# A block of tokens prepared in halves, squares added as whole tiles, and a reciprocal root taken by ScalarE, in a bidirectional encoder layer

### What is the reference?

```python
def rmsnorm(x, w):
    xf = x.astype(jnp.float32)
    y = xf * lax.rsqrt(jnp.mean(xf * xf, axis=-1, keepdims=True) + EPS)
    return (y * w.astype(jnp.float32)).astype(x.dtype)
...
        h = rmsnorm(x, norm_w[l])
        proj = jnp.einsum('bsd,de->bse', h, w_in[l])
        u_p = proj[..., OFF_UP:OFF_ZP]
        z_p = proj[..., OFF_ZP:OFF_QKV]
        qkv = proj[..., OFF_QKV:OFF_ZD]
        z_d = proj[..., OFF_ZD:OFF_B]
        b_logit = proj[..., OFF_B:OFF_A].reshape(bsz, s, N_DIRS, N_HEADS)
        a_logit = proj[..., OFF_A:IN_W].reshape(bsz, s, N_DIRS, N_HEADS)
        y_pool = pool_mixer(u_p, pool_w[l], pool_scale[l]) * jax.nn.silu(z_p)
        y_dn = deltanet_mixer(qkv, b_logit, a_logit, conv_w[l], a_log[l], dt_bias[l], head_norm_w[l], z_d)
        y = jnp.einsum('bse,ed->bsd', jnp.concatenate([y_pool, y_dn], axis=-1), w_out[l])
        x = x + y
    return rmsnorm(x, final_norm_w)
```

### Which lines change?

Five things change, all in `stage_first` (line numbers of the new kernel differ a little from those of the old one).

1. Block 0 is loaded in two halves of four feature tiles, with a semaphore each, and squared, scaled, and split in halves. The low part of its first half is made by GpSimd and that of its second half by VectorE.
2. SyncE's order: weight tile 0 and the gate weights are loaded ahead of block 1, the core table behind it, and the clearing of the row tables moves from round 0 to round 2, behind the loads of block 3 and of weight tiles 1 and 2.
3. The common wait for all parameters is gone; each use waits for its own (`consts_in`, `vecs_in`, `gate_in`).
4. `reduce` is two element-wise additions, one of 4 x 260 columns (first half of the squares plus second) and one of 2 x 260, in place of two reductions of 1040 to 260 columns. `norm_sum` adds the remaining two.
5. The reciprocal root is exp(-ln(x)/2): `take_root` is a Ln and an Exp on ScalarE, and VectorE's reciprocal is gone.

Some semaphores are merged, which frees those that the new waits need; outside this stage that only changes the numbers that are waited for.

```diff
-        ss = [sb(f"ss{n}", [P, OW]) for n in range(2)]
+        ss = sb("ss", [P, 2, OW])
...
+        FRONT, BACK = slice(0, KT // 2), slice(KT // 2, KT)
...
                     if b >= NX:
-                        sp.wait_ge(x_ready, b - NX + 1)
+                        sp.wait_ge(x_ready, b - NX + 2)
                         sp.wait_ge(lt_ps, b - NX + 1)
+                    if b == 0:
+                        for half, done in ((FRONT, front_in), (BACK, x_in[0])):
+                            sp.dma_start(ring[0][:, half, :], a["x_state"][0, :, half, :]).then_inc(done, 16)
+                        return
...
                     if r == 0:
                         load_x(2)
+                    if r == 2:
                         sp.wait_ge(constants_set, 2)
...
                 def square(b):
-                    act.wait_ge(*((own_in, 16) if b == OWN_B else (x_in[b % NX], (b // NX + 1) * 16)))
+                    if b:
+                        act.wait_ge(*((own_in, 16) if b == OWN_B else (x_in[b % NX], (b // NX + 1) * 16)))
+                        act.wait_ge(x_red, 2 * b)
                     for half in range(2):
-                        if b:
-                            act.wait_ge(x_red, 2 * b + half - 1)
+                        if b == 0:
+                            act.wait_ge((front_in, x_in[0])[half], 16)
...
                     act.wait_ge(x_ps, b + 1)
+                    w = width(b)
+                    act.activation(root[:, 0:w], X_BANK[:, 0:w], ACT.Ln, bias=eps[:, :], scale=1.0 / D
+                                   ).then_inc(x_root, 1)
+                    act.wait_ge(x_root, 2 * b + 1)
                     if b:
-                        act.wait_ge(x_rstd, b)
-                    w = width(b)
-                    act.activation(root[:, 0:w], X_BANK[:, 0:w], ACT.Sqrt, bias=eps[:, :], scale=1.0 / D
-                                   ).then_inc(x_root, 1)
+                        act.wait_ge(x_ht, b)
+                    act.activation(rstd[:, 0:w], root[:, 0:w], ACT.Exp, scale=-0.5).then_inc(x_root, 1)
...
                 def high(b):
+                    if b == 0:
+                        act.wait_ge(front_ht, 1)
+                        act.activation(sh.x_parts(0)[0][:, FRONT, :], raw(0)[:, FRONT, :], ACT.Copy).then_inc(front_hi, 1)
+                        act.wait_ge(x_ht, 1)
+                        act.activation(sh.x_parts(0)[0][:, BACK, :], raw(0)[:, BACK, :], ACT.Copy).then_inc(x_hi, 1)
+                        return
...
+                    if b == 0:
+                        pool.wait_ge(front_hi, 1)
+                        pool.tensor_tensor(lo[:, FRONT, :], raw(0)[:, FRONT, :], hi[:, FRONT, :].bitcast(F32), ALU.subtract
+                                           ).then_inc(x_ready, 1)
+                        return
...
-                pe.wait_ge(params_in, 64)
+                pe.wait_ge(consts_in, 16)
                 norm_sum(0)
+                pe.wait_ge(gate_in, 32)
...
-                dve.wait_ge(params_in, 64)
-
                 def reduce(b):
-                    for half in range(2):
-                        dve.wait_ge(x_sq, 2 * b + half + 1)
-                        if b:
-                            dve.wait_ge(x_ps, b)
-                        dve.tensor_reduce(ss[half][:, 0:width(b)],
-                                          squares[half][:, :, 0:width(b)].rearrange("p k t -> p t k"), AX.X,
-                                          ALU.add).then_inc(x_red, 1)
+                    w = width(b)
+                    dve.wait_ge(x_sq, 2 * b + 2)
+                    dve.tensor_tensor(squares[0][:, :, 0:w], squares[0][:, :, 0:w], squares[1][:, :, 0:w], ALU.add
+                                      ).then_inc(x_red, 1)
+                    dve.wait_ge(x_red, 2 * b + 1)
+                    if b:
+                        dve.wait_ge(x_ps, b)
+                    dve.tensor_tensor(ss[:, :, 0:w], squares[0][:, 0:2, 0:w], squares[0][:, 2:4, 0:w], ALU.add
+                                      ).then_inc(x_red, 1)
...
-                    dve.wait_ge(x_root, b + 1)
-                    if b:
-                        dve.wait_ge(x_ht, b)
-                    dve.reciprocal(rstd[:, 0:w], root[:, 0:w]).then_inc(x_rstd, 1)
-                    dve.wait_ge(x_rstd, b + 1)
+                    if b == 0:
+                        dve.wait_ge(vecs_in, 16)
+                    dve.wait_ge(x_root, 2 * b + 2)
                     for k in range(KT):
                         last = dve.scalar_tensor_tensor(raw(b)[:, k, :], raw(b)[:, k, :], sh.vec("norm_w", k),
                                                         rstd[:, 0:w], ALU.mult, ALU.mult)
+                        if b == 0 and k == FRONT.stop - 1:
+                            last.then_inc(front_ht, 1)
                     last.then_inc(x_ht, 1)
+                    if b == 0:
+                        hi, lo = sh.x_parts(0)
+                        dve.wait_ge(x_hi, 1)
+                        dve.tensor_tensor(lo[:, BACK, :], raw(0)[:, BACK, :], hi[:, BACK, :].bitcast(F32), ALU.subtract
+                                          ).then_inc(x_ready, 1)
```

### Where does the old version spend its time?

One profiled execution on the slowest core, in us unless ns is written; L12 is line 12 of the kernel. 1 busy time (PEld: TensorE's weight loads), 2 busy tenths in 40 slices (PEclk: granted clock), 3 DMA queues, 4 the chain that ended last, 5 costly groups with the idle time before them and its releaser, 6 DMA issues. The chain is left out here.

```text
span 1136.6 us, 21969 instructions; the slowest of 8 cores (1116.4 to 1136.6 us)
## 1 busy us (share of the span) xinstructions
PE 970.1 (85%) x8110; PEld 905.0 (80%) x8110; DVE 771.9 (68%) x1495; ACT 621.5 (55%) x1421; POOL 504.1 (44%) x713
## 2 busy tenths in 40 slices
PE   0699999979957799998999989999868987899797
PEld 0398888879957798888899878889867987888675
DVE  2889899888835477678777767778755453553584
ACT  2365656445544366566675667586635544433562
POOL 0444343211146345555564467446537666651010
PEclk9999899999978799999999999899979998899999
DMA  7234432221345654466445645655464465432562
GB/s 241 92 103 122 122 119 68 83 76 57 107 101 126 161 140 115 138 162 181 127 110 167 160 141 162 199 136 148 128 206 144 136 198 128 145 112 69 162 222 98
DMA packets 175993, 153.65 MB, mean 135 GB/s; under 512 B 56064, under 2 KB 143504, under 8 KB 174736
## 3 DMA queue, kind: packets, MB, share of 16 engines
q1 hardware_dynamic: 149984, 138.23, 42.8%
q10 hardware_dynamic: 25904, 14.03, 4.1%
HBM read 115.23 MB, written 36.99 MB: 134 GB/s over the span
## 5 line engine op out<-in xcount | busy, mean ns | idle before, releaser
L227 POOL TENSOR_TENSOR w_lo<-w_raw,w_hi 128x1024 fp32r<-128x1024 f32 x88 | 213.6, 2429 | 340.7 <-ACT w_hi L221 339.0
L268 DVE SCALAR_TENSOR_TENSOR be_acc<-own_raw,vecs_sb,be_acc 128x256 f32<-128x256 f32 x288 | 213.9, 746 | 38.5 <-ACT be_acc L256 30.8
L268 DVE SCALAR_TENSOR_TENSOR fi_acc<-fi_row,vecs_sb,fi_acc 128x256 f32<-128x256 f32 x256 | 168.3, 668 | 26.5 <-ACT fi_acc L256 19.5
L248 PE MATMUL bank<-fi_x_hi,w_hi 128*128 128x260 f32 x512 | 153.9, 301 | 5.0 <-POOL fi_x_lo L518 5.0
L248 PE MATMUL bank<-fi_x_hi,w_lo 128*128 128x260 f32 x512 | 150.0, 293 | 0.0
L248 PE MATMUL bank<-fi_x_lo,w_hi 128*128 128x260 f32 x512 | 149.7, 292 | 0.0
L248 PE MATMUL bank<-x_late_hi,w_hi 128*128 128x260 f32 x384 | 116.8, 304 | 19.0 <-POOL w_lo L227 9.9
L248 PE MATMUL bank<-x_own_hi,w_hi 128*128 128x272 f32 (+1 forms) x384 | 115.9, 302 | 8.3 <-POOL w_lo L227 8.3
L221 ACT ACTIVATE w_hi<-w_raw 128x1024 fp32r<-128x1024 f32 x88 | 93.8, 1066 | 47.8 <-DMA w_raw<-in_w_tiles 47.6
L248 PE MATMUL bank<-x_own_lo,w_hi 128*128 128x272 f32 (+1 forms) x384 | 115.5, 301 | 0.0
L248 PE MATMUL bank<-x_late_hi,w_lo 128*128 128x260 f32 x384 | 115.1, 300 | 0.0
(11 more groups left out here) (230 smaller groups left out, 2289.0 us busy)
## 6 DMA issues: line engine op xcount, KB each, us to landing
w_raw<-in_w_tiles SPq DMA_DIRECT2D x88, 512.0 KB, 4.4
sc_k<-kvq_rows SPq DMA_DIRECT2D x36, 256.0 KB, 4.6
sc_dmat<-gc_rows SPq DMA_DIRECT2D x36, 256.0 KB, 5.7
l_rows<-sc_lt SPq DMA_DIRECT2D x36, 256.0 KB, 5.6
sc_tm<-t_rows SPq DMA_DIRECT2D x36, 256.0 KB, 3.8
sc_v<-kvq_rows SPq DMA_DIRECT2D x36, 256.0 KB, 6.3
kvq_rows<-be_acc ACTq DMA_DIRECT2D x69, 128.0 KB, 3.9
kvq_rows<-fi_acc SPq DMA_DIRECT2D x64, 128.0 KB, 3.1
```

The lines of the kernel that those rows point to most:

```text
L227: pool.tensor_tensor(sh.w_lo[weight_slot(t)][:, :, :], sh.w_raw[raw_slot(t)][:, :, :], sh.w_hi[weight_slot(t)][:, :, :].bitcast(F32), ALU. ...
L248: last = pe.matmul(bank[:, 0:width], w[:, k, :], v[:, k, part], start=(m == 0), stop=(m == 3 * KT - 1))
L268: dve.scalar_tensor_tensor(acc, row[:, at + tap:at + tap + OWN], sh.conv(x.block, tap, CONV_TILE[x.kind] + x.h), acc, ALU.mult, ALU.add).t ...
```

### How fast was the old version?

| what | value |
|---|---|
| median of 3 runs | 1133.35 us |
| the profiled execution's own time | 1138.46 us |
| its span (slowest core, number 7) | 1136.6 us |
| spans of the eight cores | 1116.4 to 1136.6 us |
| TensorE busy, share of the span | 970.1 us, 85% |
| VectorE busy | 771.9 us, 68% |
| ScalarE busy | 621.5 us, 55% |
| GpSimd busy | 504.1 us, 44% |
| mean granted TensorE clock, core 7 | 0.944 |

### What happened to the run time?

New time over old: 0.9892, so faster.

The changed kernel takes 1124.58 us in the median (9 runs, 1120.59 to 1166.9), the kernel before in the same session 1134.42 us (9 runs, 1132.17 to 1164.71). The ratio is 0.9892 with a 95% interval from 0.9868 to 0.9917: faster by 1.1%. Predicted were 1124 us, within 1112 to 1134. The medians are over all nine executions, the ratio leaves out those in which the cores of a die had a lower clock, such as the highest in either bracket; the medians lie 9.8 us apart, and 1.08% of 1134.42 are 12.3 us.

A forecast was written before the change was run, and what follows sets the result against it. The prediction saw a chain of single steps until 54 us, then dense rounds bound by VectorE, slowed by GpSimd. Start -9 and rounds -0.5 made -9.5 us: 1129.0 from the profiled 1138.46, 1124 from the median 1133.35; range 1112 to 1134.

The forecast's parts named there:

- The common wait (5.8 us): Start of the first stage: dropping the wait for all parameters brings 5.8 us of block 0's earlier scaling.
- The way to unit 1: Start, step by step to unit 1's first matmul: 45.3 us against 54.06, 8.8 us earlier.
- The sum of -9 for the start: Start up to unit 1: 9 us earlier, taken between 7 and 10.5.
- The additions at +0.43 a round: Dense rounds 3 to 6: additions plus GpSimd work no longer hidden, 4.32 against 3.89 us, +1.7 in core 7.
- the additions overlap after all: Rival, 15%: in the dense rounds additions run beside GpSimd or its work falls elsewhere; up to 3.7 a round, 1109 to 1115.
- -3.6 to 0: Dense rounds: the reciprocal's 1.78 us is gained only at starts where VectorE did not wait for the root.
- -0.5 for all rounds together: Dense rounds: additions and dropped reciprocal taken together, 0.5 us faster over all rounds.
- The marks set for "wrong": Signs against the forecast: rounds 27 us or less, VectorE idle at rounds' last units, a load gap, unit 1 after 48.
- the slower case: Rival, 10%: dense rounds 3 to 7 each lose 3 us through the added loads, 1139 in all.
- The added loads make it slower: Rival, 10%: in rounds 3 to 7 later keys' squares make TensorE wait, its clock falls; 15 us lost, 1139.
- Each load costs more than it shows: Rival, 7%: a drain of 1.4 us per load at the start and in most of five rounds, 7 to 8, 1132.
- One load serves both: Rival, 3%: Ln and Exp share one table load, 1.28 us less in five rounds, 1118.

The follow-up runs named there:

- e12: The changed kernel with block 0 whole and the load order of before, leaving only the own waits of the start's edits; 1123.43 us, ratio 0.985.
- e4: The kernel before with additions for the squares' reductions and Ln and Exp for Sqrt and reciprocal, old start kept; 1127.53 us, ratio 0.9875.
- e2: The kernel before with only the squares' reductions replaced by whole-tile additions; ratio 1.0004.
- e3: The kernel before with only Ln and Exp on ScalarE in place of Sqrt and VectorE's reciprocal; ratio 0.9962.
- e5: The changed kernel itself, run again beside later experiments; 1125.43 us, ratio 0.9833.
- e6: The changed kernel with the reductions of before in place of the additions; 1122.75 us, ratio 0.9826.
- e8: The changed kernel with GpSimd's low part of blocks 2 to 6 cut to one of eight feature tiles, the rest zero; ratio 0.9777.
- e7: The changed kernel with the next block's Ln and Exp ahead of the SiLU of the last but one unit in rounds 2 to 6; ratio 0.9839.

### Why was the prediction right, and where it was not?

- **The common wait (5.8 us) was the start's main term: right.** VectorE's first addition was expected at 10.1 and stands at 9.37; e12 against e4 gives 6.0 at unit 1 for that wait alone.
- **The way to unit 1: right in core 5 within 1 us but for one step.** Block 0 scaled by 19.9 (19.22), squares of block 1 from 18.5 (19.00), block 0's low part done at 27.6 (27.74), block 3 asked for at 27.7 (27.77), unit 1 at 45.3 (45.01). The one is tile 1, predicted for 35.2 and there by 36.34. Its low part was to end at 39.9, held up by the addition for block 2, and ended at 39.85, but by luck: in core 5 it was not held up, and the late tile cost as much. In the seven other cores the addition does hold it up. The high part of block 1 was predicted to end at 39.2 and ended at 39.86, level with that low part. Block 1's low part, assumed at 4.63, took 4.92, beside VectorE's second addition (37.67 to 40.41).
- **The sum of -9 for the start was right in size:** -7.6 at unit 1 in the mean, -8.9 at the scaling of block 2. Core 7 of the kernel before, from which it was worked out, was the latest of the eight, 54.1 where the mean was 52.5; the difference should have been taken from the mean of the cores; in core 7 itself unit 1 came 9.3 earlier (44.8). Two parts of the change inside that sum were no help: with both, unit 1 stands at 44.9 and 45.2, with neither at 44.3, with the halves alone at 42.8 and with the order alone at 44.2.
- **The additions at +0.43 a round: right alone, wrong beside Exp.** e2 gave +0.9 for five rounds where four were to give 1.7. With Exp in the kernel they shorten the five rounds, by 2.5 (e4 against e3) and 1.3 (e5 against e6). So pricing the two edits one by one and adding them was wrong as well. The rival *the additions overlap after all* fell all the same: in the changed kernel the 0.70 us addition beside GpSimd takes 2.75 (113.24 above) and the 1.24 us one 3.40. It holds throughout the first 230 us of the changed kernel's eight cores: of 173 two-operand operations of VectorE that begin while a subtraction of GpSimd runs, 157 end only behind it, and beside the 16 others it is GpSimd's that is held (3.03 to 3.84 us in place of 2.4). The Trainium skill, "SBUF — State Buffer", section "SBUF: two separate sides", has the same rule, an exclusive lock that the later one waits for, and these rows agree.
- **The failed step is the reciprocal: "-3.6 to 0", and with it "-0.5 for all rounds together". Measured: -6.3.** The mechanism was named rightly: it is only gained where VectorE does not wait for the chain on ScalarE. A round that ends in a late start lasts 29.95 us in the mean of the 7, as long as the rounds before (29.9). The 33 others last 28.4, 1.5 less, where the prediction's two prices give 1.78 - 0.43 = 1.35; and 33 times 1.5 over eight cores is 6.2 a core, the measured 6.3. What was read wrongly is how often. The prediction took a start with a wait of 0.77 for the root as one at which Exp would be late as well, and 33 of 40 starts were of that kind; after, 7 are. What it left out is that the place of GpSimd's 4.7 us in the round is not fixed. With the edits that subtraction slides from the unit before the last (where it delays the SiLU ahead of Ln) onto the last one, or into VectorE's idle time before it, and there it covers Ln, load and Exp. Without most of the subtraction, in e8, 40 of 40 starts are late. With the additions alone the subtraction stays where it was at 31 of 40 starts, with Exp alone at 17, with both at 7 (e2, e3, e4). Over the kernels that have Exp where the changed kernel has it and GpSimd's work whole, fewer late starts go with shorter rounds: with 19 the five take 148.0 us, with 15 and 14 146.1 and 145.2, with 9 to 11 144.0 to 145.5, with 8 and 7 143.9 and 143.2. The late start is the sign of such a round and not what makes it long: e7 takes the waits away, and the rounds stay. Why the subtraction slides, and at which starts, stays open.
- **What was to be seen and was not:** rounds 29.5 to 30.5 us apart (they are 27.4 to 30.8, 28.6 in the mean), VectorE idle for some 2.5 us before each scaling (at 7 starts of 40). The marks set for "wrong" gave a warning: idle time of VectorE at the last unit came, 14.9 us a core in the five rounds against 2.6, and yet the rounds were shorter. The prediction took such idle time to come on top of VectorE's work; here it takes the place of work that is gone. That sign was put down for the slower case, and it does not tell one from the other.
- **The added loads make it slower: fell.** Its first steps came: behind a late start ScalarE's keys' squares end at 138.55 in core 7, and TensorE, which waits for them, begins at 138.60 after 5.9 us, over the 4 that were named; and VectorE waits 5.07 us at a last unit (156.67 above), over the 2 from which that rival was to decide. The slower rounds did not. In core 7 the granted clock from 180 to 200 us is 0.95, with 0.91 in the earlier trace rows: it did not fall.
- **Each load costs more than it shows: fell.** Ln at 13.61 lasts 0.48, the load begins at 14.10, Exp at 15.40, 1.30 later. Of the drain beside a load that the Trainium skill has in "ScalarE: Activation LUTs", section "What ACT_TABLE_LOAD costs", nothing is to be seen in that row; with its 1.38 us Exp would have begun near 16.8.
- **One load serves both: fell.** Each Ln has a load ahead of it and each Exp another, 8 and 8 in the program, as the order of the new kernel's instructions had it.
- **Why 1124 came out nevertheless: by luck.** The stage ends 14.5 us earlier, not 9.5, and nearly all of it arrives at the end: in the profiled executions the mean span is 12.9 shorter and the slowest core's 13.7 (1136.6 and 1122.9). The 1.5 between stage and end (803.2 to 804.7 us) are no step that was missed, since that part, which no edit touches, lies anywhere from 799.2 to 807.9 in these kernels. What hid the 5 us is the base. The profiled execution of the kernel before lies 4.0 above its median of nine (1138.46 and 1134.42), that of the changed kernel 0.15 above its own, so 13.7 between the profiled ones became 9.8 between the medians. From the profiled execution the prediction had 1129.0, and 1124.73 was measured. When the changed kernel was run again, e5, the medians lay 18.6 apart.

### What carries over to other kernels?

Where VectorE and GpSimd slow each other, add up both engines' work in one sum before you price an edit of either: 1.95 us a round less of VectorE gave nothing by itself (e2), and 4 us less of GpSimd gave 1.5 (e8), with VectorE idle before every last unit. A new chain on a third engine is free if it lies beside a stretch in which those two block each other; count at how many starts that is so, over all cores, and do not expect the pattern of the old kernel to stay under the edit. And split a common wait for parameters first: it brought 6.0 us at unit 1 (e12 against e4), where the whole change brought 7.6, and halves and new order together nothing. Last, see how far the profiled execution of the kernel before lies from its own median before you trust a total: here it was 4.0 of 9.8 us.

### What did the runs show of the hardware?

- An Exp over 128x260 takes 0.42 us, less than Ln's or Sqrt's 0.48, and a load of its table 1.28 with the Exp 1.30 behind the load's begin.
- An operation of VectorE with two operands and a subtraction of GpSimd take turns: the addition that begins at 25.43 beside a GpSimd operation of 24.37 to 27.74 ends at 28.83, 1.09 behind it, where it takes 1.24 alone. The hold goes both ways: that GpSimd operation takes 3.37 us for half a block (half of 4.60 is 2.3) and has 2.23 left when VectorE's half, 23.93 to 25.51, has ended.
- A reduction, with one operand, neither waits nor holds: beside the reductions of e6 the low part of weight tile 1 takes 2.38 us in core 7, beside the addition of the changed kernel 3.48.
